# Both own tiles first, and no filler products between the row transposes

**Profiler page.** How to read it: one execution, slowest core, us unless ns; L and a number is a source line. 1 busy time by engine, 2 the same in 40 slices (tenths; PEclk the granted TensorE clock), 3 DMA queues, 4 the chain that set the end, 5 groups by cost and what they waited for, 6 DMA issues and landing times.

```text
span 297.1 us, 4352 instructions; the slowest of 8 cores (295.3 to 297.1 us)
## 1 busy us (share of the span) xinstructions
PE 287.8 (97%) x1625; PEld 250.6 (84%) x1625; DVE 240.7 (81%) x408; ACT 168.7 (57%) x294; POOL 20.3 (7%) x30
## 2 busy tenths in 40 slices
PE   5999999999999999999999999999999999999992
PEld 3879988879999999999998988887888888888881
DVE  1587768997999899999999999999998647746625
ACT  3577535546575848475676665854695444443420
POOL 1100040000020201010110101000000000000001
PEclk9999999999999999999999999999999999999999
DMA  6999652464636343334444444354448963363003
GB/s 127 349 316 288 204 174 110 164 261 145 202 120 244 143 141 142 143 142 143 149 151 176 151 176 164 128 183 141 141 159 289 285 258 145 146 218 130 2 0 141
DMA packets 8516, 51.22 MB, mean 172 GB/s; under 512 B 1328, under 2 KB 1456, under 8 KB 2864
## 3 DMA queue, kind: packets, MB, share of 16 engines
q1 hardware_dynamic: 8352, 50.95, 49.5%
q10 hardware_dynamic: 144, 0.00, 0.0%
HBM read 49.90 MB, written 1.05 MB: 171 GB/s over the span
## 4 chain that ended last, share of the span: by engine, by line
PE 86%; DVE 8%; DMA 2%; ACT 2%; issue 1%; DVEq 0%; POOL 0%; POOLq 0%; ACTq 0%
PE ring_ps L364 28%; PE ring_ps L355 23%; PE ring_ps L341 15%; PE side_ps L364 7%; PE ring_ps L441 3%; DVE w_lo L838 3%; PE side_ps L473 3%; PE side_ps L500 3%; DMA gpre_cols<-g_pre 2%; DVE att L835 1%; PE side_ps L483 1%; DVE qu L838 1%; DVE kk L838 1%; PE side_ps L398 1%; PE ring_ps L387 1%
## 5 line engine op out<-in xcount | busy, mean ns | idle before, releaser
L624 ACT ACTIVATE w_hi<-w_raw 128x1024 fp32r<-128x1024 f32 x90 | 93.5, 1054 | 57.6 <-PE ring_ps L364 29.1
L838 DVE TENSOR_TENSOR w_lo<-w_raw,w_hi 128x1024 fp32r<-128x1024 f32 x90 | 112.8, 1268 | 12.9 <-ACT w_hi L624 12.4
L355 PE MATMUL ring_ps<-h_both,w_hi 128*128 128x512 f32 x192 | 69.7, 400 | 0.0
L364 PE MATMUL ring_ps<-w_hi,h_both 128*128 128x512 f32 x176 | 55.8, 392 | 0.0
L355 PE MATMUL ring_ps<-h_both,w_lo 128*128 128x256 f32 x192 | 49.9, 280 | 0.0
L341 PE MATMUL ring_ps<-h_both,w_hi 128*128 128x258 f32 x256 | 46.1, 282 | 0.0
L355 PEld LDWEIGHTS ring_ps<-h_both,w_hi 128*128 128x128 f32 x192 | 35.8, 188 | 6.7
L341 PEld LDWEIGHTS ring_ps<-h_both,w_hi 128*128 128x128 f32 x256 | 39.3, 188 | 0.3
L364 PEld LDWEIGHTS ring_ps<-w_hi,h_both 128*128 128x128 f32 x176 | 33.1, 188 | 6.8
L355 PEld LDWEIGHTS ring_ps<-h_both,w_lo 128*128 128x128 f32 x192 | 36.3, 189 | 1.4
L341 PE MATMUL ring_ps<-h_both,w_lo 128*128 128x258 f32 x128 | 36.1, 282 | 0.0
(11 more groups left out here) (133 smaller groups left out, 410.0 us busy)
## 6 DMA issues: line engine op xcount, KB each, us to landing
w_raw<-weights SPq DMA_DIRECT2D x44, 1024.0 KB, 5.6
x_rows<-x SPq DMA_DIRECT2D x2, 512.0 KB, 7.1
w_raw<-weights SPq DMA_DIRECT2D x2, 512.0 KB, 9.2
out<-zc SPq DMA_DIRECT2D x4, 256.0 KB, 2.0
zc<-x SPq DMA_DIRECT2D x1, 512.0 KB, 12.8
prob<-g_post SPq DMA_DIRECT2D x1, 512.0 KB, 7.4
mask<-masks SPq DMA_DIRECT2D x1, 384.0 KB, 7.8
rope<-tables SPq DMA_DIRECT2D x1, 192.0 KB, 6.4
```

The lines of the kernel that those rows point to most:

```text
L355: ins = nc.tensor.matmul(dst, w, moving, start=kt == 0 and n == 0, stop=kt == KT - 1 and n == 1)
L364: ins = nc.tensor.matmul(dst, left[:, kt, cols], w[:, a, :], start=kt == 0 and n == 0, stop=kt == KT - 1 and n == 2)
L624: return nc.scalar.activation(dst, src, ACT.Copy)
L838: return nc.vector.tensor_tensor(dst, a, b, ALU.subtract)
```

**Timings so far.**

| | before |
|---|---|
| median of three runs | 299.76 us |
| the profiled execution, its time | 298.79 us |
| its span, slowest core | 297.1 us |
| spans of the eight cores | 295.3 to 297.1 us |
| TensorE matmul busy | 287.8 us (97%) |
| VectorE busy | 240.7 us (81%) |
| ScalarE busy | 168.7 us (57%) |
| DMA, read and written | 49.90 MB and 1.05 MB |

**Task.**

```python
def hybrid_layer(x, g_pre, g_post, w_in, w_conv, sinks, w_proj_conv, w_proj_attn, w_out):
    h = rmsnorm(x, g_pre)
    proj = jnp.einsum('btd,de->bte', h, w_in)
    xc, bg, cg, zc, q, k, v, za, ga, gb = jnp.split(proj, SPLIT_IDX, axis=-1)
    ua = jax.nn.silu(zc) * short_gated_conv(xc, bg, cg, w_conv)
    ya = jnp.einsum('btc,cd->btd', ua, w_proj_conv)
...
    ub = jax.nn.silu(za) * sliding_window_attention(q, k, v, sinks)
    yb = jnp.einsum('bta,ad->btd', ub, w_proj_attn)
    merged = jax.nn.sigmoid(ga) * ya + jax.nn.sigmoid(gb) * yb
    y = jnp.einsum('btd,de->bte', merged, w_out)
    return x + rmsnorm(y, g_post)
```

**Patch.** The rows of the second own tile are loaded ahead of the first weights. ScalarE squares both own tiles first, and then copies in the order first halves, second halves, for both tiles; VectorE scales both tiles before it subtracts. TensorE transposes three of the four halves before its first product and the fourth after the first four products, and the order of the 24 products of the first two slabs follows the new order of the copies. The seven fillers ahead of `spread_gain` stay; the three behind it, and two behind each half of the first tile's transposes, are gone. `own_count` gives the place of an own half in the new order.

```diff
@@ -272,6 +272,11 @@
         out_stored = sem("out_stored")
         N_CONSTS = 4 * 16
 
+        def own_count(n, half):
+
+
+            return TT * half + n + 1
+
         def token_cols(t):
             return slice(t * P, (t + 1) * P)
 
@@ -290,8 +295,9 @@
             def load_x(t):
                 sp.dma_start(input_rows(t), x[t * P:(t + 1) * P, :]).then_inc(x_loaded[t], 16)
 
+            for n in range(TT):
+                load_x(TILE_ORDER[n])
             for unit in range(2):
-                load_x(TILE_ORDER[unit])
                 sp.dma_start(w_raw[:, 0, unit, :], weights[PAIRS[0], :, unit * COLS:(unit + 1) * COLS])\
                     .then_inc(first_loaded[unit], 16)
             load_pair(1)
@@ -393,7 +399,7 @@
                 pe.wait_ge(x_normed, TT * n + half + 1)
                 if n >= 2:
 
-                    pe.wait_ge(h_ready, TT * (n - 2) + half + 1)
+                    pe.wait_ge(h_ready, own_count(n - 2, half))
                 for c in range(half * SLABS, (half + 1) * SLABS):
                     ins = nc.tensor.transpose(rows_ps(n)[:, c, :], x_normed_rows[t][:, c * P:(c + 1) * P], ident[:, :])
                 ins.then_inc(h_transposed, 1)
@@ -402,7 +408,7 @@
 
                 hi, lo = parts(unit, 2)
                 pe.wait_ge(w_hi_ready, unit + 1)
-                pe.wait_ge(h_hi_ready, TT * t + 1)
+                pe.wait_ge(h_hi_ready, own_count(t, 0))
                 for a in range(2):
                     nc.tensor.matmul(bank(USE_GA[0] + t), h_hi[:, 2 * unit + a, own_cols(t)], hi[:, a, :],
                                      start=unit == 0 and a == 0, stop=False)
@@ -416,7 +422,7 @@
 
             def first_slab_low_rows(unit, t):
                 hi, lo = parts(unit, 2)
-                pe.wait_ge(h_ready, TT * t + 1)
+                pe.wait_ge(h_ready, own_count(t, 0))
                 for a in range(2):
                     ins = nc.tensor.matmul(bank(USE_GA[0] + t), h_lo[:, 2 * unit + a, own_cols(t)], hi[:, a, :],
                                            start=False, stop=False)
@@ -431,7 +437,7 @@
 
                     pe.wait_ge(x_normed, TT * TILES)
                 wait_bank(USE_KV + n)
-                pe.wait_ge(h_ready, TT * (n + 1))
+                pe.wait_ge(h_ready, TT * max(n + 1, TT))
                 for unit in (KV, KV_LAST):
                     wait_weights(unit)
                     hi, lo = parts(unit, SLABS)
@@ -527,27 +533,26 @@
             pe.wait_ge(zeros_set, 1)
             warm_up(7)
             spread_gain()
-            warm_up(3)
-            for half in range(2):
-                transpose_h(0, half)
-                warm_up(2)
+            for n in range(TT):
+                transpose_h(n, 0)
+                if n == 0:
+                    transpose_h(n, 1)
             first_slab_high(0, 0)
             first_slab_low_rows(0, 0)
-            first_slab_low_weights(0, 0)
-            first_slab_high(1, 0)
-            first_slab_low_rows(1, 0)
-            transpose_h(1, 0)
-            first_slab_low_weights(1, 0)
+            transpose_h(1, 1)
             first_slab_high(0, 1)
-            first_slab_low_weights(0, 1)
-            first_slab_high(1, 1)
-            first_slab_low_weights(1, 1)
-            transpose_h(1, 1)
-            for unit in range(2):
-                first_slab_low_rows(unit, 1)
+            for t in range(TT):
+                first_slab_low_weights(0, t)
+            first_slab_low_rows(0, 1)
+            for t in range(TT):
+                first_slab_high(1, t)
+            for t in range(TT):
+                first_slab_low_weights(1, t)
+            for t in range(TT):
+                first_slab_low_rows(1, t)
             for s in range(2, SLABS):
                 for t in range(TT):
-                    pe.wait_ge(h_ready, TT * (t + 1))
+                    pe.wait_ge(h_ready, own_count(t, 1))
                     wait_weights(s)
                     ins = slab(s, s, t, bank(USE_GA[0] + t), h_hi, h_lo, own_cols(t))
                 ins.then_inc(unit_done, 1)
@@ -763,15 +768,15 @@
 
             act.dma_start(gpre_cols[:, :], g_pre).then_inc(gpre_loaded, 16)
             input_squares(TILE_ORDER[0])
+            input_squares(TILE_ORDER[1])
             input_hi(0, 0)
             weights_hi(0)
-            input_squares(TILE_ORDER[1])
+            input_hi(1, 0)
             weights_hi(1)
-            input_hi(0, 1)
-            input_hi(1, 0)
+            for n in range(TT):
+                input_hi(n, 1)
             weights_hi(2)
             weights_hi(3)
-            input_hi(1, 1)
             input_squares(TILE_ORDER[2])
             for unit in (KV, KV_LAST, Q, Q + 1):
                 weights_hi(unit)
@@ -858,7 +863,7 @@
 
             def input_lo(n, half):
                 cols = token_cols(TILE_ORDER[n])
-                dve.wait_ge(h_hi_ready, TT * n + half + 1)
+                dve.wait_ge(h_hi_ready, own_count(n, half) if n < TT else TT * n + half + 1)
                 tiles = slice(half * SLABS, (half + 1) * SLABS)
                 minus(h_lo[:, tiles, cols], rows_ps(n)[:, tiles, :], f32(h_hi[:, tiles, cols])).then_inc(h_ready, 1)
 
@@ -1068,18 +1073,17 @@
             nc.vector.tensor_copy(gpre_wide, gpre_cols[:, :].unsqueeze(2).broadcast_to([P, KT, P]))\
                 .then_inc(gpre_widened, 1)
             dve.wait_ge(gpre_ready, 1)
-            for half in range(2):
-                input_norm(0, half)
+            for n in range(TT):
+                for half in range(2):
+                    input_norm(n, half)
             input_lo(0, 0)
             weights_lo(0)
-            input_norm(1, 0)
+            input_lo(1, 0)
             weights_lo(1)
-            input_norm(1, 1)
-            input_lo(0, 1)
-            input_lo(1, 0)
+            for n in range(TT):
+                input_lo(n, 1)
             weights_lo(2)
             weights_lo(3)
-            input_lo(1, 1)
             for half in range(2):
                 input_norm(2, half)
             for unit in (KV, KV_LAST, Q, Q + 1):
```

**Estimate beforehand.** The prediction took TensorE, without idle time from the third slab on, as the bound. A 1.8 us earlier start plus 1.7 to 3.0 us lost gave -0.1 to +1.2 us; taking +0.8, it forecast 300.6 us, range 298.5 to 302.3.

**After the run.** Run time went up by 5.8%.

The changed kernel takes 316.47 us, the median of five runs (316.26 to 317.12), against 299.76 us before (298.95 to 300.93). The ratio is 1.0581, with a 95% interval of 1.0543 to 1.0619: 16.7 us slower. The profiled execution took 316.42 us, with a span of 314.7 us. That ratio compares executions in which all eight cores behave alike; where only some of them are slow, the time is the same, since the slowest core sets it.

The account below looks back on a forecast made before the run.

Parts of the forecast that it names:

- the rest of the span follows unchanged once the third slab starts: From the third slab, at 20.05 us before, TensorE has no idle time, so the change is worth what it moves that start.
- the new order brings the third slab forward by 1.8 us: First product at about 12.2 us, then 5.5 us of products and 0.5 us of transposes: third slab 1.8 us earlier.
- forecast start of 18.3 us: Third slab's start on TensorE under the new order, near 18.3 us against 20.05 us before, ahead of any half-rate loss.
- without fillers TensorE begins its products at half rate, and 1.7 to 3.0 us are lost: With gaps until 12.2 us, first products run at about half rate for 3.5 to 6 us, half of it lost.
- lower end of the estimate, 3.5 us at half rate: Shortest time the first products were expected to stay at about half rate, giving the 1.7 us loss.
- what TensorE did at 6.66 us: Claim that fillers occupied TensorE from 6.66 us, so about 6 us of almost unbroken work came before full rate.
- the two nearly cancel, for -0.1 to +1.2 us: Sum of the 1.8 us gain and 1.7 to 3.0 us loss; slowest of eight cores put at +0.8 us.
- 298.0 us as the other side: TensorE already fast by 12.2 us, the whole 1.8 us stays: 298.0 us; faster by over 0.5% had chance 0.10.

**Why the prediction was wrong.**

The main cause of the outcome is a drop of TensorE's granted clock to 0.81, which the new order of copies and products sets off. It lasted about 160 us, on six of the eight cores of the profiled execution, and cost 18 us on each: the products from the third slab to the last took 271.0 to 271.2 us on every profiled core whose clock stayed up, in this kernel and the variants of it, and 288.9 to 289.3 us on every one whose clock fell. With the fillers (products with zeros) put back, the new order dropped too (315.9 us), and the old order without them mostly did not (300.5 us). What in the new order sets the drop off is, by the runs so far, its first products without a pause: with three short waits of TensorE among them, and the kernel otherwise the same, it took 300.8 us instead of 316.5 us, and no core dropped. That run did not have the changed kernel beside it on its chip, which was not the one of the runs with and without fillers, so a part of the chip in it is not ruled out.

- **Step: the rest of the span follows unchanged once the third slab starts.** This is the step that failed. It was read from a TensorE that is busy all of the time, and it stays busy all of the time after the change. But the products from the third slab to the last, the same ones in the same order, took 289.1 us on core 4 where they took 271.0 us before. TensorE's busy share did not change with the clock (50.00 of 50 us from 100 to 150 us in both kernels), and the forecast took the 1.00 of the clock column before the change as given for the kernel after it. No term of the sum, no rival and no chance allowed for a granted clock that the change itself lowers.
- **Step: the new order brings the third slab forward by 1.8 us.** Right in its direction, but twice too large. Core 4 moved by 1.9 us (20.1 to 18.1 us), but before the change it was one of the two latest of the eight cores. The forecast start of 18.3 us is the mean of the eight cores when the fillers are put back into the new order; the mean before the change is 19.2 us, so the order is worth 0.9 us. The spans agree: with the fillers put back, the cores whose clock stayed up took 295.5 us (mean of six), against 296.6 us for the cores of the kernel before that ran beside it (mean of 72), 1.1 us less.
- **Step: without fillers TensorE begins its products at half rate, and 1.7 to 3.0 us are lost.** The mechanism was right, and the size too large. The twelve transposes after the change go at half rate, and the third slab starts at 19.4 us in the mean without the fillers and at 18.3 us with them, a loss of 1.1 us; the spans of cores whose clock stayed up give 1.5 us (297.0 against 295.5 us). Taking the fillers out of the kernel before cost 1.2 us (300.5 against 299.3 us). The lower end of the estimate, 3.5 us at half rate, rests on no row of the trace of before; measured, half rate lasted from 0.8 us (core 1) to 6.0 us (core 3) after the first product, 2.4 us in the mean. And what TensorE did at 6.66 us was not fillers but the transposes of the gain, which the change keeps; the fillers began at 8.25 us.
- **Step: the two nearly cancel, for -0.1 to +1.2 us.** On cores whose clock stayed up they do: 297.0 us (mean of eight) against 296.8 us (mean of 176 cores of the kernel before). Both terms were too large, so that their sum comes out right is in part luck: the third slab starts 0.2 us later in the mean of the eight cores, and 0.7 us later on the latest of them (20.7 against 20.1 us). But the time is that of the slowest core, and in every execution at least four of the eight cores had dropped. By these spans the range of 298.5 to 302.3 us would have held the time without the drop; no execution of the changed kernel shows it.
- **Step: 298.0 us as the other side.** This supposed that a TensorE already at full rate ahead of its first product keeps the whole gain. With seven more fillers up front it was at full rate by then, and the kernel took 315.6 us: the gain is there on the cores that did not drop (295.3 us, mean of ten), but in every execution at least four cores dropped.

The trace of before could not tell the time of the drop, but it had what the sum passed over: in the kernel before TensorE had 0.25 us of idle time among its products from 15 to 19 us on core 4, and 0.82 us from 12 to 14 us on core 5, and the new order has none there. That this idle time is what kept the clock up before is not shown.

The Trainium skill, in "TensorE: Matmul & The Clock Gate", Part 1, tells of a peak-current limiter that takes the clock of a whole die to 13/16 once three of its cores run dense matmuls, and holds it while the load lasts. The 0.81 of the windows agrees with 13/16. The rest is decided by the measurement: in the kernel before all eight cores run dense products for 280 us at 1.00, after the change cores 0 and 1 are at 0.81 while cores 2 and 3 of the same die stay at 1.00, and the clock returns after about 160 us although TensorE stays busy for all of 190 to 240 us.

**What to carry to other kernels.**

Where all cores run TensorE without a pause, look at the granted clock of every core before anything else, and time the same products in both kernels instead of reading busy time. A schedule that packs the start of the dense part on every engine can cost far more than the microsecond or two that it gains: 18 us on each core that dropped, here. With a few short waits on TensorE there (0.76 and 0.68 us of idle time on core 5) the kernel took 15.7 us less. Test such an order apart from other parts of a change: the load order changed nothing clear of the noise, and the fillers were worth 1.1 to 1.5 us. Run each variant on the chip that showed the effect, with the kernel that showed it beside it.

**What the runs showed of the hardware.**

- The drop is one event with a long tail: on core 0 from about 22.1 to 180.7 us, on core 4 from about 19.5 to 179.3 us (clock 0.81 in between), and on core 4 it did not come again from 190 to 240 us, where TensorE is busy for all of the 50 us.
- It comes to neighbouring cores together: in the profiled execution at 21.9 and 22.1 us on cores 1 and 0, 19.3 and 19.5 us on 5 and 4, and never to one of a pair alone in any of the runs.
- A granted clock of 0.81 does not slow products by 1/0.81 = 1.23: the products that core 4 ran in 159.8 us at 0.81 took 141.5 us at 1.00, a factor of 1.13. Two products of 512 columns start 0.26 us apart instead of 0.23 us.
- Work that runs unbroken is not enough for it: the kernel before runs 346 products in the same 50 us without a pause at 1.00. Nor is an unbroken start: after the change cores 2 and 3 were busy 2.00 of 2 us in each window from 12 to 18 us, the first part of it at half rate, and kept their clock, and with 14 fillers up front cores 0 and 1 did so at full rate (1.89 to 2.00 of 2 us). The drops came with an unbroken start, in a stretch in which VectorE and ScalarE copied nearly without a pause as well; whether it takes both was not tried.
